# Attention weights turned by plain transposes, their inverse sums applied to the results, and several heads a unit in the first tiles

**Trace summary.** The page is one execution under the profiler, slowest core; times in us unless marked ns, Lnnn a source line. Parts: engine busy times, 40 slices in busy tenths (PEclk is TensorE's granted clock), DMA queues, the critical chain, the costliest instruction groups (busy, mean ns, idle before and its releaser), DMA issues.

```text
span 1594.7 us, 22574 instructions
## 1 busy us (share of the span) xinstructions
PE 1308.4 (82%) x7672; PEld 758.0 (48%) x7673; DVE 558.7 (35%) x1167; ACT 308.0 (19%) x760; POOL 195.8 (12%) x208
## 2 busy tenths in 40 slices
PE   2999998899999899999996399979787578698700
PEld 2545556667777656666674243334333233243300
DVE  3260026667766423333333601112211111122157
ACT  0111133444444301111121011111111011011100
POOL 1050000000000000000000111101111111010048
PEclk9999996799999999999996599989999799799855
DMA  9311020000002140100045339999989999999472
GB/s 343 122 67 53 0 51 1 1 1 1 2 1 54 56 156 0 40 27 28 27 165 222 147 134 401 397 346 391 395 326 407 393 385 399 356 382 396 147 282 92
DMA packets 88388, 286.86 MB, mean 180 GB/s; under 512 B 16257, under 2 KB 18689, under 8 KB 87201
## 3 DMA queue, kind: packets, MB, share of 16 engines
q1 hardware_dynamic: 73824, 264.84, 43.6%
q0 software_dynamic: 9504, 16.80, 2.9%
q10 hardware_dynamic: 4896, 2.71, 0.6%
HBM read 271.34 MB, written 29.88 MB: 189 GB/s over the span
## 4 chain that ended last, share of the span: by engine, by line
PE 77%; issue 8%; DVE 7%; POOL 2%; ACTq 2%; ACT 2%; DMA 1%; POOLq 0%; DVEq 0%; SPq 0%
PE psS L1572 12%; PE psS L1422 11%; PE psS L1287 7%; PE psS L1633 6%; PE psS L1551 5%; PE psT L1367 5%; PE psS L1339 4%; PE psM L1484 4%; PE psS L1616 2%; PE psT L1534 2%; PE psS L1564 2%; PE psS L1327 2%; PE psM L1386 2%; PE psS L1344 2%; PE psT L1217 2%
## 5 line engine op out<-in xcount | busy, mean ns | idle before, releaser
L1572 PE MATMUL psS<-w_gu,xgT 128*64 128x512 f32 x832 | 196.7, 627 | 33.3 <-issue 33.2
L504 POOL TENSOR_TENSOR rstd<-var,neghalf 128x1 f32<-128x1 f32 x32 | 46.5, 1453 | 731.9 <-DVE var L837 731.9
L1572 PEld LDWEIGHTS psS<-w_gu,xgT 128*64 128x64 f32 x832 | 60.9, 144 | 153.7 <-issue 153.7
L1367 PE MATMUL psT<-diag,prob 128*128 128x128 f32 (+1 forms) x816 | 114.8, 288 | 16.9 <-DVE diag L951 8.7
L1367 PEld LDWEIGHTS psT<-diag,prob 128*128 128x128 f32 (+1 forms) x816 | 103.3, 191 | 40.0 <-DVE diag L951 25.5
L1422 PE MATMUL psS<-w_o,yT 128*128 128x512 f32 x256 | 113.8, 600 | 3.7 <-DMA w_o<-in_w_o 3.7
L1287 PE MATMUL psS<-hT,w_in_sb 128*128 128x512 f32 x256 | 112.7, 601 | 1.5 <-ACT hT L632 1.5
L1633 PE MATMUL psS<-w_dn,actT 128*64 128x512 f32 x416 | 96.5, 599 | 1.2 <-issue 1.2
L1551 PE MATMUL psS<-w_gu,xgT 128*32 128x256 f32 x1152 | 79.2, 424 | 22.1 <-issue 22.1
L1287 PEld LDWEIGHTS psS<-hT,w_in_sb 128*128 128x128 f32 x256 | 49.2, 193 | 62.5 <-issue 60.5
L1339 PE MATMUL psS<-kcat,qcat 96*128 96x512 f32 (+3 forms) x192 | 78.7, 520 | 0.0
(11 more groups left out here) (303 smaller groups left out, 1852.2 us busy)
## 6 DMA issues: line engine op xcount, KB each, us to landing
w_gu<-in_w_gate_up SPq DMA_DIRECT2D x66, 2048.0 KB, 22.3
w_dn<-in_w_down SPq DMA_DIRECT2D x33, 2048.0 KB, 15.9
h_scratch<-hring SPq DMA_DIRECT2D x16, 512.0 KB, 4.4
pair<-expert_rows_scratch SPq DMA_DIRECT2D x8, 1024.0 KB, 12.5
hring<-h_scratch SPq DMA_DIRECT2D x12, 512.0 KB, 4.7
hring<-in_x SPq DMA_DIRECT2D x8, 512.0 KB, 8.9
w_in_sb<-in_w_in SPq DMA_DIRECT2D x1, 2560.0 KB, 25.5
w_mk_sb<-in_w_mk SPq DMA_DIRECT2D x1, 2048.0 KB, 15.6
```

Source lines behind the costliest of these rows:

```text
L504: nc.gpsimd.tensor_tensor(rstd[:, n:n + 1], var[:, n:n + 1], neghalf[:, 0:1], ALU.pow).then_inc(rstd_ready, 1)
L1367: ins = mm(psT[0:keys, n % 2, i * P:(i + 1) * P], block_, diag[:, m % 2, d, :], start=True, stop=True)
L1572: ins = mm(bank(2 + c)[c * HALF_P:(c + 1) * HALF_P, :], xgT[s][:, k, 0:HALF_P], w_gu[w][:, k, c * 512:(c + 1) * 512], start=(k == 0), stop ...
```

**Old kernel.**

- time, median of 3 runs (lowest to highest): 1595.81 us (1589.73 to 1598.59)
- time of the profiled execution: 1596.53 us
- its span: 1594.7 us
- mean granted TensorE clock: 0.905
- busy over the span: TensorE, VectorE, ScalarE: 1308.4, 558.7, 308.0 us
- TensorE busy in 350-400, 400-450, 450-500, 500-550 us: 47.35, 48.27, 48.68, 47.91 us
- VectorE busy in the same: 34.20, 35.43, 34.51, 28.65 us
- granted clock in 270-280, 290-300, 300-310, 330-340 us: 0.53, 0.83, 0.50, 0.83
- granted clock in each stretch from 350 to 550 us: 1.00
- eight products with the diagonal in one run, from 250.93 us (L1367): 1.16 us
- eight plain transposes of `hring` in one run, from 648.22 us (L1217): 1.04 us
- keys' rotated rows copied to the other heads by DMA, issue to landing: 7.1 us, 896 KB, done before 238 us
- first scores of an `m` unit: 248.59 us

**Computes.**

```python
# latent attention, 8 heads: queries of 64 plain and 32 rotated values, block-causal by chunks of 64
q_pe, k_pe = apply_rope(q_pe, cos, sin), apply_rope(k_rope, cos, sin)   # [x1*cos - x2*sin, x1*sin + x2*cos]
s = (einsum('bqhd,bkhd->bhqk', q_nope, k_nope) + einsum('bqhr,bkr->bhqk', q_pe, k_pe)) * scale
p = softmax(where(chunk(q) >= chunk(k), s, -inf))
y_mla = einsum('bhqk,bkhd->bqhd', p, v)
# sliding-window attention, 8 heads on 2 key heads: bias, this chunk and the one before, one sink a head
s = einsum('bcqkgd,bcskd->bckgqs', q, k) * 64 ** -0.5 - slopes * dist
y_swa = einsum('bckgqs,bcskd->bcqkgd', softmax(concat([s, sink]))[..., :-1], v)
h = layer_norm(ALPHA * h + concat([y_mla, y_swa]) @ w_o)
```

**Modification.**

- The weights are turned by a transpose against the identity. The diagonal matrices and their 80 makings are gone; VectorE forms the inverse sums once for each of the two results of a tile.
- TensorE spreads these inverse sums over `psN`, by eight small products for each result (`spread_inverse_sums`); ScalarE copies them to `spread`, and VectorE multiplies the result in `psM` by them on the way to `yT`. The result now has all its 128 rows in `psM`.
- The rotated queries are kept as two sets of 32 rows, the one times cosine and the other times sine, in one operation of VectorE; the rotated keys stand twice in `kcat`, and the score product sums over 128 rows instead of 96.
- An `m` unit holds 4 heads in tiles 0 and 1, 2 heads in tiles 2 and 3, and one head in the others. A unit of several heads is weighed by itself and not with its neighbour.

```diff
+def heads_in(j):
+
+    return 4 if j < 2 else 2 if j < 4 else 1
+
+
 def attention_units():
     units = [("q", 0, 0), ("q", 0, 1)]
     for j in range(NT):
         units += [("s", j, 0), ("s", j, 1)]
-        for h in range(MLA_HEADS):
+        for h in range(0, MLA_HEADS, heads_in(j)):
             if h in (0, 4) and j + 1 < NT:
                 units.append(("q", j + 1, h // 4))
             units.append(("m", j, h))
...
+def closes_pair(u):
+
+    kind, j, h = u
+    return (kind == "m" and heads_in(j) > 1) or h % 2 == 1
+
+
+N_WEIGHED, WEIGHED_BY = 0, {}
+for u in SOFTMAXED:
+    WEIGHED_BY[u] = N_WEIGHED + 1
+    N_WEIGHED += closes_pair(u)
+
+
 def chunks_of(u):
     kind, j, _ = u
     if kind == "m":
-        return 1 if j < 4 else 2
+        return 1 if j == 0 else 2
     if kind == "s":
         return 1 if j == 0 else 2
     return 0
...
             return v.to_broadcast([P, v.shape[1]])
-        N_PAIRS = len(SOFTMAXED) // 2
-        LAST_OF_TILE = {u for u in UNITS if u[0] in "ms" and u[2] == (MLA_HEADS if u[0] == "m" else SWA_KV) - 1}
+        LAST_OF_TILE = {u for u in UNITS if u[0] in "ms" and u[2] == (MLA_HEADS - heads_in(u[1]) if u[0] == "m" else SWA_KV - 1)}
         FREE_S = [(len(SCORED) + 1 - s) // 2 for s in range(2)]
-        results = psM[0:MLA_V, :], psN[MLA_V:P, :]
+        results = psM[0:MLA_V, :], psM[MLA_V:P, :]
+
+        def result_no(u):
+            return 2 * u[1] + (u[0] == "m")
         def evac_keys(eng, copy, odd):
...
             src = psT[:, CHUNK_NO[u, c] % 2, :].rearrange("p (k n) -> p k n", n=P)
             dst = probT[N_SOFT[u] % 4]
             if kind == "m":
-                k = min(4, j + 1 - 4 * c)
+                k = min(4, heads_in(j) * (j + 1) - 4 * c)
                 return dst[:, 4 * c:4 * c + k, :], src[:, 0:k, :]
             return (dst[:, 0:4, :], src) if c == 0 else (dst[CHUNK:P, 4:8, :], src[0:CHUNK, :, :])
...
             for c in range(2):
                 n = CHUNK_NO["kpe", 0, c]
                 actq.wait_ge(t_full, n + 1)
-                nc.scalar.copy(kcat[NOPE:QK, 0, c * HALF:(c + 1) * HALF], psT[0:ROPE, n % 2, :]).then_inc(t_free[n % 2], 1)
+                nc.scalar.copy(kcat[NOPE:P, 0, c * HALF:(c + 1) * HALF], psT[0:2 * ROPE, n % 2, :]).then_inc(t_free[n % 2], 1)
             def softmax(u):
...
                 if kind == "q":
-                    actq.wait_ge(rope_read, 2 * j + h + 1)
-                    nc.scalar.copy(qcat[0:NOPE, j % 2, 4 * h:4 * h + 4, :], four(psS[0:NOPE, n % 2, 0:512])).then_inc(s_free[n % 2], 1)
+                    actq.wait_ge(s_full, n + 1)
+                    nc.scalar.copy(qcat[0:NOPE, j % 2, 4 * h:4 * h + 4, :], four(psS[0:NOPE, n % 2, 0:512])).then_inc(qn_ready, 1)
                     return
                 m = N_SOFT[u]
                 actq.wait_ge(mx_ready, m + 1)
                     prev = SOFTMAXED[m - 3]
                     actq.wait_ge(t_full, CHUNK_NO[prev, chunks_of(prev) - 1] + 1)
                 if kind == "m":
-                    w = (j + 1) * P
-                    nc.scalar.activation(prob[m % 3][:, 0:w], psS[:, n % 2, 0:w], ACT.Exp, bias=neg_max[:, m % 4, 0:1],
-                                         accum_out=sums_m[:, j % 2, h:h + 1]).then_inc(s_free[n % 2], 1)
+                    w, nh = (j + 1) * P, heads_in(j)
+                    for i in range(nh):
+                        ins = nc.scalar.activation(prob[m % 3][:, i * w:(i + 1) * w], psS[:, n % 2, i * (D // nh):i * (D // nh) + w], ACT.Exp,
+                                                   bias=neg_max[:, m % 4, i:i + 1], accum_out=sums_m[:, j % 2, h + i:h + i + 1])
+                    ins.then_inc(s_free[n % 2], 1)
                 else:
                     lo = CHUNK if j == 0 else 0
                     for i in range(GQ):
...
                         m = N_SOFT[u]
                         if m >= 4:
-                            actq.wait_ge(pv_full, m // 2 - 1)
+                            actq.wait_ge(pv_full, WEIGHED_BY[SOFTMAXED[m - 4]])
                         actq.wait_ge(t_full, n + 1)
                         dst, src = turned(u, c)
                         nc.scalar.copy(dst, src).then_inc(t_free[1], 1)
-
-            def evac_result(u):
-
-                kind, j, h = u
-                actq.wait_ge(pv_full, N_SOFT[u] // 2 + 1)
-                tok = slice(j * P, (j + 1) * P)
-                chunks = slice(0, 4) if kind == "m" else slice(4, 8)
-                nc.scalar.copy(yT[0:MLA_V, chunks, tok], four(results[0]))
-                nc.scalar.copy(yT[MLA_V:P, chunks, tok], four(results[1])).then_inc(y_ready, 1)
             for j in range(NT):
                 actq.wait_ge(vv_full, j + 1)
...
                 if 0 <= t - 2 < len(UNITS):
                     evac_odd(UNITS[t - 2])
                 if t >= 3 and UNITS[t - 3] in LAST_OF_TILE:
-                    evac_result(UNITS[t - 3])
+                    actq.wait_ge(ri_full, result_no(UNITS[t - 3]) + 1)
+                    nc.scalar.copy(spread[:, :], psN[:, :]).then_inc(spread_ready, 1)
             for s in range(NT + 4):
...
             V.tensor_tensor(krot[:, :, 16:ROPE], x1, kang[:, 1, :, :], ALU.mult)
             settle(V.tensor_tensor(krot_t[:, :, :], x2, kang[:, 0, :, :], ALU.mult))
-            V.tensor_tensor(krot[:, :, 16:ROPE], krot[:, :, 16:ROPE], krot_t[:, :, :], ALU.add).then_inc(krot_ready, 1)
+            settle(V.tensor_tensor(krot[:, :, 16:ROPE], krot[:, :, 16:ROPE], krot_t[:, :, :], ALU.add))
+            V.tensor_copy(krot[:, :, ROPE:2 * ROPE], krot[:, :, 0:ROPE]).then_inc(krot_ready, 1)
             evac_keys(dve, V.tensor_copy, 1)
             def scores(u):
...
                 if kind == "q":
-                    cos, sin = (cs[x, j * P:(j + 1) * P].unsqueeze(1).to_broadcast([ROPE, 4, P]) for x in (slice(NOPE, QK), slice(QK, P)))
-                    ps = psS[:, n % 2, 0:512]
-                    dst = qcat[NOPE:QK, j % 2, 4 * h:4 * h + 4, :]
-                    V.tensor_tensor(dst, four(ps[NOPE:QK, :]), cos, ALU.mult)
-                    settle(V.tensor_tensor(four(ps[QK:P, :]), four(ps[QK:P, :]), sin, ALU.mult))
-                    V.tensor_tensor(dst, dst, four(ps[QK:P, :]), ALU.add).then_inc(rope_read, 1)
+                    turns = cs[NOPE:P, j * P:(j + 1) * P].unsqueeze(1).to_broadcast([2 * ROPE, 4, P])
+                    V.tensor_tensor(qcat[NOPE:P, j % 2, 4 * h:4 * h + 4, :], four(psS[NOPE:P, n % 2, 0:512]), turns,
+                                    ALU.mult).then_inc(s_free[n % 2], 1)
                     return
                 m = N_SOFT[u]
                 if kind == "m":
-                    w = (j + 1) * P
-
-                    settle(V.memset(psS[0:CHUNK, n % 2, w - CHUNK:w], MASKED))
-                    V.tensor_reduce(neg_max[:, m % 4, 0:1], psS[:, n % 2, 0:w], X, ALU.max, negate=True).then_inc(mx_ready, 1)
+                    w, nh = (j + 1) * P, heads_in(j)
+                    by_head = psS[:, n % 2, :].rearrange("p (h w) -> p h w", h=nh)
+                    settle(V.memset(by_head[0:CHUNK, :, w - CHUNK:w], MASKED))
+                    V.tensor_reduce(neg_max[:, m % 4, 0:nh], by_head[:, :, 0:w], X, ALU.max, negate=True).then_inc(mx_ready, 1)
                     return
                 lo = CHUNK if j == 0 else 0
                 if m >= 3:
...
                         m = N_SOFT[u]
                         if m >= 4:
-                            dve.wait_ge(pv_full, m // 2 - 1)
+                            dve.wait_ge(pv_full, WEIGHED_BY[SOFTMAXED[m - 4]])
                         dve.wait_ge(t_full, n + 1)
                         dst, src = turned(u, c)
                         V.tensor_copy(dst, src).then_inc(t_free[0], 1)
-            def diagonals(u):
+            def one_over_sums(u):
                 kind, j, h = u
-                n, m = N_SCORE[u], N_SOFT[u]
+                r = rinv[:, result_no(u) % 2, :]
                 if kind == "m":
+                    n = N_SCORE[u]
                     dve.wait_ge(s_free[n % 2], n // 2 + 1)
-                    settle(V.reciprocal(rinv[:, 0:1], sums_m[:, j % 2, h:h + 1]))
+                    V.reciprocal(r, sums_m[:, j % 2, :]).then_inc(rinv_ready, 1)
                 else:
-                    dve.wait_ge(p_ready, 2 * j + h + 1)
-                    hs = slice(h * GQ, (h + 1) * GQ)
-                    settle(V.tensor_tensor(rinv[:, 0:GQ], sums_s[:, j % 2, hs], sink_e[:, j % 2, hs], ALU.add))
-                    settle(V.reciprocal(rinv[:, 0:GQ], rinv[:, 0:GQ]))
-                if m >= 2:
-                    prev = SOFTMAXED[m - 2]
-                    dve.wait_ge(t_full, CHUNK_NO[prev, chunks_of(prev) - 1] + 1)
-                for i in range(GQ if kind == "s" else 1):
-                    ins = V.tensor_scalar(diag[:, m % 2, i, :], ident[:, :], rinv[:, i:i + 1], None, ALU.mult)
-                ins.then_inc(diag_ready, 1)
-                dve.wait_ge(diag_ready, m + 1)
+                    dve.wait_ge(p_ready, 2 * j + 2)
```

(107 more changed lines are left out.)

**Estimate beforehand.** TensorE was taken to bound the kernel from 237 to 555 us; 8 us added, less 9 us idle and 6 us clock, gave -7, and about 3 us for shorter waits made -10 us: 1586 us, range 1573 to 1599 us.

**Outcome.** Run time went down by 3.6%.

The changed kernel takes 1538.95 us (median of 4 runs, 1533.51 to 1544.78) against 1597.2 us of the kernel before, run beside it: a ratio of 0.9636, 95% interval 0.9577 to 0.9694. The profiled execution took 1539.6 us, with a span of 1537.8 us.

What follows compares the result with a forecast made beforehand.

Steps and rivals of the forecast that it cites:

- The turning: On TensorE, turning the weights was to stay: eight transposes take 1.04 us against 1.16 us for eight products.
- The spreading: 128 added products of 64 columns, 8 for each of 16 results: about 8 us with the change-over, all on TensorE's path.
- The clock: In the first tiles, 6 us of the clock's loss were to be saved because TensorE pauses less.
- the fewer hand-overs: In the first four tiles 32 units were to become 12, so fewer hand-overs there; no separate size given.
- About 12 us less idle time: TensorE's idle time: 9 us counted as saved, and about 3 us less for shorter waits behind the first tiles.
- the 4.4 us of the forecast: TensorE's total wait for the diagonals, which was to go with them.
- its 80 diagonals: Part of VectorE's load that was to go, with two of three rotating operations, so that waits for turned weights shrink.

**Why the prediction was wrong.**

The direction was right and the size was not: 10 us were forecast, 58 us were measured.

- **The turning was taken to cost the same by a transpose as by a product. Wrong, and the main miss.** The forecast compared "eight transposes" of 1.04 us with "eight products" of 1.16 us. Both are counts of instructions. An f32 product here is two matmul instructions and a transpose of f32 is one, so the eight instructions were four products. The 408 blocks took 816 instructions and 114.8 us before, and take 408 and 60.0 us now. With the turning put back to an f32 product, alone in the changed kernel, the attention stretch grew by 22.6 us and the kernel by 28 us, to 1567.16 us. With the transpose alone in the kernel before, the stretch shrank by 25.1 us. This is the main cause of the gain, 28 of 58 us, though in the stretch, with 22.6 of 52.1 us, it is just ahead of the new way of normalising and rotating (20.8 us). The count of a group, held against the number of blocks in the code, would have told it beforehand: 816 for 408. The Trainium skill, "TensorE: Matmul & The Clock Gate", section "Part 4: PE-mode transpose", describes a transpose as one MATMUL in a mode of its own and puts it, for bf16, at about 275 ns in a kernel. The trace agrees for f32, with a median of 273 ns for one instruction, the fill included. The Trainium skill, "FP8 and Floating Point Precision", section "TensorE Precision Notes", speaks of four passes for true FP32. The trace is near that: in runs of products at the full clock the instructions started 0.112 us apart, so a product took 0.22 us, and four times 128 columns at 2.4 GHz are 0.21 us.

- **The spreading was put at 8 us, all on TensorE's path. Wrong in both halves.** The same count of instructions was missed: 8 products are 16 instructions and 1.09 us, 17.5 us in all. But with only two of the eight products, where 13 us of work are left out, the attention stretch fell by just 4.4 us. TensorE waited for ScalarE instead: ahead of the sliding-window weighing 6.2 us, where it had waited 1.7 us.

- **The clock was to give back 6 us, because TensorE pauses less. Right in kind, too small, and not for the reason given.** The forecast put the clock's loss from 240 to 300 us at about 8 us, but the granted clock of 0.74 in these 60 us makes it about 16 us. From 240 to 340 us the granted clock was 0.76 before and is 0.93 after. As an estimate, an engine that is busy throughout loses 24 of 100 us at 0.76, and 7 at 0.93. With one head a unit the clock stayed at 0.93, so the fewer hand-overs are not the cause. With six of the eight spreading products left out it was 0.91, so the added work is not the cause either, and with the old rotation it was 0.97, so neither is the rotation. With product turning and one head a unit, so that only the normalising and the rotation are new, it was 1.00, and the stretch was 20.8 us shorter than before in spite of the added spreading. All the kernels without diagonals had 0.91 to 1.00 there; the two with diagonals had 0.76 and, with transposes, 0.78. That points at the diagonals, but they were not put back alone. How they hold the clock down is not shown either: TensorE's idle time in these 100 us was 14.4 us before and 15.7 us in the kernel with one head a unit and a clock of 0.93, so the sum of the pauses does not tell, and the shorter chain was not tried apart from the smaller load of VectorE.

- **About 12 us less idle time were expected. It was 2.9 us.** In the attention stretch TensorE was idle for 29.1 us before and is idle for 26.2 us now. The waits for the diagonals went. They were 8.7 us; the 4.4 us of the forecast leave out what lies before 270 us, and its 80 diagonals were 128, as each sliding-window unit made four. The waits for VectorE's copies fell from 8.1 to 3.8 us, but those for ScalarE's copies rose from 5.8 to 14.4 us. The turning got shorter, so the copies behind it now end last. What fewer units bring is real and smaller than the rest: with one head a unit the stretch was 9.1 us longer with transposes, and 8.7 us longer with products.

In the attention stretch the forecast's own terms came out so: turning 54.8 us less, where it had nothing; spreading 17.5 us more and not 8; idle time 2.9 us less and not 12; and, as an estimate from 0.93 over 331.8 us and 0.97 over 279.7 us, 15 us less lost to the clock and not 6. That makes 55 us less, against 52.1 us measured; the terms overlap a little, since some of the 114.8 us were spent at the low clock.

Step by step the parts of the change add up in the stretch, from the kernel before on: 20.8 us for normalising and rotating without the diagonals (331.8 to 311.0), 8.7 us for several heads a unit (to 302.3), 22.6 us for the transposes (to 279.7). In the medians the same steps are 10, 16 and 28 us. This difference stays open. The expert part took 677 to 694 us in the profiled executions that had identical work there, and was longest with one head a unit (690.5 and 693.5 us), which nothing in the edits explains. Some of it is scatter: these two executions were near the slow end of their kernels' runs (1560.9 us of 1546.6 to 1560.9, and 1589.1 us of 1575.9 to 1591.1).

**What to carry to other kernels.**

Count the instructions of a group against the operations in the code before taking a mean duration as the cost of an operation: an f32 product was two matmul instructions, an f32 transpose one, so turning by a product with a diagonal, which looks free because it also scales, took 114.8 us and not 60.0 us. Scaling behind the weighing needs work only once for each of the 16 results (eight small products, a copy and a multiplication) and not for each of 80 units, and it keeps small operations out of the chain between two TensorE steps. Where an experiment leaves out part of the computation, compare the stretch that was changed, not the total, if later work depends on the data.

**What the runs showed of the hardware that was not expected.**

- More work gave a faster clock: with the turning by products the granted clock was 1.00 from 240 to 340 us, with transposes 0.93, with the same chain otherwise. In the kernels with the diagonals this did not show: 0.76 with products, 0.78 with transposes. With the full clock and with shorter waits, only 22.6 us of 45 us of added matmul time were paid.
- At the same busy share of TensorE, 89.8 of 100 us, the clock was 0.93 with transposes and several heads a unit, and 1.00 with products and one head a unit.
- Pairs of products with 64 columns of weights, which write rows 0 to 63 and 64 to 127 of one buffer, ran side by side as the pairs in two buffers had: 16 such instructions took 1.09 us, about as long as eight instructions of full-width transposes (1.04 us).
